# Moving the starts of the TensorE operands in SBUF: input tiles 320 elements apart, no gap between the two weight parts

**Profile.** The page is one execution under the profiler, slowest core; times in us unless marked ns, Lnnn a source line. Parts: engine busy times, 40 slices in busy tenths (PEclk is TensorE's granted clock), DMA queues, the critical chain, the costliest instruction groups (busy, mean ns, idle before and its releaser), DMA issues.

```text
span 1625.7 us, 33790 instructions
## 1 busy us (share of the span) xinstructions
PE 1613.0 (99%) x12606; PEld 1535.6 (94%) x12606; DVE 1185.9 (73%) x2000; ACT 910.8 (56%) x1501; POOL 315.6 (19%) x347
## 2 busy tenths in 40 slices
PE   9999999999999999999999999999999999999998
PEld 8898888899999998989999999999999898999998
DVE  7678888886655787868866657665568786887754
ACT  5567888854444566555544444444456665554543
POOL 1031222210002116424300010000103653520001
PEclk9999999999999999999999999999999999999999
DMA  8455999845555543435555555555545343565554
GB/s 290 141 186 190 334 349 368 297 151 173 175 173 177 163 154 119 142 109 165 189 174 175 173 170 181 171 177 171 179 159 176 120 156 120 180 196 189 183 184 139
DMA packets 88507, 301.59 MB, mean 186 GB/s; under 512 B 9553, under 2 KB 16721, under 8 KB 88017
## 3 DMA queue, kind: packets, MB, share of 16 engines
q1 hardware_dynamic: 84048, 295.93, 54.2%
q10 hardware_dynamic: 4352, 4.20, 0.9%
HBM read 298.74 MB, written 1.34 MB: 185 GB/s over the span
## 4 chain that ended last, share of the span: by engine, by line
PE 97%; DVE 1%; ACT 1%; DMA 0%; issue 0%; SPq 0%; DVEq 0%; ACTq 0%
PE PS L1160 25%; PE PS L1162 25%; PE PS L1161 25%; PE PS L1626 3%; PE PS L1625 3%; PE PS L1624 3%; PE PS L1806 1%; PE PS L1770 1%; PE PS L1780 1%; PE PS L1790 1%; PE PS L1810 1%; PE PS L1169 1%; PE PS L1570 0%; PE PS L1171 0%; PE PS L1170 0%; PE PS L1349 0%
## 5 line engine op out<-in xcount | busy, mean ns | idle before, releaser
L1969 DVE TENSOR_TENSOR w_lo<-raw,w_hi 128x1024 fp32r<-128x1024 f32 x486 | 611.2, 1262 | 200.1 <-ACT w_hi L614 139.7
L1160 PE MATMUL PS<-x_hi,w_hi 128*128 128x272 f32 (+1 forms) x2320 | 672.8, 290 | 3.0 <-DVE x_lo L1974 1.7
L1162 PE MATMUL PS<-x_hi,w_lo 128*128 128x272 f32 (+1 forms) x2320 | 662.8, 286 | 0.0
L1161 PE MATMUL PS<-x_lo,w_hi 128*128 128x272 f32 (+1 forms) x2320 | 660.9, 285 | 0.0
L1160 PEld LDWEIGHTS PS<-x_hi,w_hi 128*128 128x128 f32 x2320 | 437.0, 188 | 9.2 <-issue 4.5
L1161 PEld LDWEIGHTS PS<-x_lo,w_hi 128*128 128x128 f32 x2320 | 437.9, 189 | 0.3
L1162 PEld LDWEIGHTS PS<-x_hi,w_lo 128*128 128x128 f32 x2320 | 437.1, 188 | 0.0
L614 ACT ACTIVATE w_hi<-raw 128x1024 fp32r<-128x1024 f32 x326 | 339.9, 1054 | 140.5 <-PE PS L1162 124.7
L618 ACT ACTIVATE w_hi<-raw 128x1024 fp32r<-128x1024 f32 x160 | 169.8, 1061 | 224.1 <-PE PS L1162 224.1
L1160 PE MATMUL PS<-a_hi,w_hi 128*128 128x272 f32 (+1 forms) x1024 | 292.3, 285 | 0.0
L1162 PE MATMUL PS<-a_hi,w_lo 128*128 128x272 f32 (+1 forms) x1024 | 292.2, 285 | 0.0
(11 more groups left out here) (406 smaller groups left out, 1884.0 us busy)
## 6 DMA issues: line engine op xcount, KB each, us to landing
raw<-stream SPq DMA_DIRECT2D x486, 512.0 KB, 3.5
G<-stream SPq DMA_DIRECT2D x60, 512.0 KB, 5.4
biasB<-rpbz ACTq DMA_DIRECT2D x16, 256.0 KB, 3.8
G<-b1mats SPq DMA_DIRECT2D x2, 1024.0 KB, 7.3
raw<-stream SPq DMA_DIRECT2D x6, 256.0 KB, 6.0
h<-xT SPq DMA_DIRECT2D x4, 272.0 KB, 4.7
mat<-mats SPq DMA_DIRECT2D x1, 1080.0 KB, 5.0
out<-qk SPq DMA_DIRECT2D x3, 256.0 KB, 2.5
```

The lines of the kernel that those rows point to most:

```text
L1160: pe.matmul(ps, hi, rh, start=first, stop=False)
L1161: pe.matmul(ps, hi, rl, start=False, stop=False)
L1162: return pe.matmul(ps, lo, rh, start=False, stop=last)
L1969: dve.tensor_tensor(w_lo[:, slot, :], raw_at(n) if isinstance(n, int) else raw[:, slot, :], w_hi[:, slot, :].bitcast(F32), ALU.subtract).t ...
```

**Timings so far.**

- time, median of 3 runs: 1627.16 us (1625.73 to 1628.2)
- profiled execution, own time: 1627.5 us
- profiled execution, span: 1625.7 us
- PE busy: 1613.0 us, 99% of the span
- PE weight load busy: 1535.6 us, 94%
- DVE busy: 1185.9 us, 73%
- ACT busy: 910.8 us, 56%
- chain of work that ended last: 97% PE; 25% each on lines 1160, 1161 and 1162
- mean granted TensorE clock: 0.998 of full speed

**Reference program.**

```python
def swiglu(h, w_in, w_out):
    gate, up = jnp.split(h @ w_in, 2, axis=-1)
    return (jax.nn.silu(gate) * up) @ w_out

def second_block(...):
    for l in range(DEPTH_2):        # 2 layers, D_MODEL = 1024, D_FF = 2816, L = 272 tokens
        h = h + 0.5 * swiglu(rms_norm_2(h, ffn1_norm[l]), ffn1_w_in[l], ffn1_w_out[l])
        h = h + hybrid_mixer(rms_norm_2(h, mix_norm[l]), w_in[l], ...)
        h = h + 0.5 * swiglu(rms_norm_2(h, ffn2_norm[l]), ffn2_w_in[l], ffn2_w_out[l])
    return rms_norm_2(h, final_norm)[:, META:]
```

**Modification.** The kernel computes the same values with the same instructions in the same order; the places of tensors in SBUF change. The 64-byte gap between `w_hi` and `w_lo` goes, so all blocks of both weight parts start at 128 modulo 256 bytes (before, those of `w_lo` started at 192). The eight tiles of `x_hi` and of `x_lo` now lie 320 elements (1280 bytes) apart and all start at 192 modulo 256; before, they went through 192, 0, 64 and 128 in turn. The tiles of `a_hi` and `a_lo` stay 272 elements apart, but begin at 128 and 0 modulo 256 where they began at 192 and 64. The flat views of the four tensors follow the new pitch.

```diff
+X_PITCH, A_PITCH = L + 48, L + 0
...
         raw = sb("raw", [P, RING, BLK * P])
         w_hi = sb("w_hi", [P, RING, BLK * P], F32R)
-        sb("gap_w_lo", [P, 16])
         w_lo = sb("w_lo", [P, RING, BLK * P], F32R)
         h = sb("h", [P, KD, L])
-        x_hi = sb("x_hi", [P, KD, L], F32R)
-        x_lo = sb("x_lo", [P, KD, L], F32R)
-        a_hi = sb("a_hi", [P, FT, L], F32R)
-        a_lo = sb("a_lo", [P, FT, L], F32R)
+        sb("gap_x_hi", [P, 16])
+        x_hi_t = sb("x_hi", [P, KD, X_PITCH], F32R)
+        x_hi = x_hi_t[:, :, 0:L]
+        x_lo_t = sb("x_lo", [P, KD, X_PITCH], F32R)
+        x_lo = x_lo_t[:, :, 0:L]
+        sb("gap_a_hi", [P, 48])
+        a_hi_t = sb("a_hi", [P, FT, A_PITCH], F32R)
+        a_hi = a_hi_t[:, :, 0:L]
+        a_lo_t = sb("a_lo", [P, FT, A_PITCH], F32R)
+        a_lo = a_lo_t[:, :, 0:L]
...
-        a_hi_f, a_lo_f, x_hi_f, x_lo_f = (a[:, :, :].rearrange("p a b -> p (a b)") for a in (a_hi, a_lo, x_hi, x_lo))
+        a_hi_f, a_lo_f, x_hi_f, x_lo_f = (a[:, :, :].rearrange("p a b -> p (a b)") for a in (a_hi_t, a_lo_t, x_hi_t, x_lo_t))
```

**Estimate beforehand.** The prediction took TensorE's issue of matmuls to bound the kernel; 6,960 matmuls on x tiles, each changed by about 0 ns, summed to 0 us, so no change: 1626.5 us, range 1614 to 1637.

**After the run.** Run time stayed within half a per cent, up by 0.32%.

The changed kernel takes 1632.64 us (median of 8 runs, 1631.27 to 1633.2) where the kernel before takes 1627.3 us (median of 8). The ratio is 1.0032, with a 95% interval of 1.0022 to 1.0041: slower by 5.3 us. The profiled execution has a span of 1629.5 us at a mean granted clock of 0.998; it is the fastest of its eight, so the two profiles lie closer together (3.8 us) than the two medians.

A forecast was written before the change was run, and what follows sets the result against it.

The forecast's parts named there:

- what bounds the kernel: Wherever the change acts: TensorE's issue of matmuls, one every 125.4 ns from 800 to 1000 us; VectorE and ScalarE have slack.
- the starts cost nothing, so the sum is 0: Matmuls on x tiles: 6,960, each changed by about 0 ns whatever the moving tile's start, so 0 us.
- The row: PE timeline before, tiles 1 to 5: products 0.37 to 0.39 us apart; tile 4, at 192, claimed no dearer than 125.8 ns.
- no penalty to win back at w_lo's start: Low weights' matmuls: 286 ns each, no idle time before them, so the start at 192 shows no penalty.
- the way to slower: Products on x tiles: weight loads and moving reads collide in every one, 1.2 ns on 6,960 matmuls, 8 us, 1635 us; slower 0.23.
- The range: Whole kernel: 1614 to 1637 us, said to come from one ns either way on each x-tile matmul, 7 us.

The follow-up runs named there:

- the small kernel: Only the three-matmul products on resident operands, rest of the whole program left out, w_lo at eight places, x tiles both ways; a chunk takes 2,720 to 3,040 ns.

**Why the prediction was wrong.**

The kernel before takes 1627.3 us and the changed one 1632.64 us, 0.32% more. The prediction had said no change, 1626.5 us, and a 0.23 chance of slower; 1632.64 lies inside its range of 1614 to 1637, but the direction that it held likeliest is wrong.

**The main cause.** Starting `w_lo` at 128 instead of 192 modulo 256 bytes lengthened the distance between matmul starts on the x tiles. With only that undone in the changed kernel the time fell from 1632.64 to 1626.54 us; with only that done to the kernel before it rose from 1627.24 to 1631.68 us. All x tiles at one phase alone gave 1628.74 us (ratio 1.0008, 0.9999 to 1.0017). At 272 columns the two parts add up to more than their sum: 125.6 ns a matmul before, 126.1 with `w_lo` moved, 125.5 with x moved, 126.6 with both.

**Right: what bounds the kernel.** The prediction said that TensorE's issue of matmuls sets the time and that the change can act only through the time one of them takes with its weight load. From 800 to 1000 us PE is busy for all 200 us in both kernels, at full granted clock, with 1,595 matmuls before and 1,586 after. A kernel with nothing but such matmuls on resident operands gave the two pairings 125.6 and 126.7 ns, and the same when ScalarE, VectorE and the DMAs did the splitting work beside it. So the loss needs no other engine. The Trainium skill, SBUF — State Buffer, section "Who interferes with whom", says that TensorE never waits on another engine for SBUF; the equal 1,118 matmuls in 140 us, quiet and busy, agree.

**Wrong: the starts cost nothing, so the sum is 0.** This is the step that failed: the change per matmul on an x tile was put at about 0 ns and measured 0.79 ns (5.51 us on 6,960 matmuls). The zero rested on one product of three matmuls in the kernel before, whose moving tile starts at 192 as all x tiles do after the change. In that product `w_lo` still started at 192; in the changed kernel it starts at 128, and that is what costs. For the x tiles by themselves the conclusion came true: with `w_lo` left at 192, one phase takes 125.5 ns a matmul against 125.6 before, and over the whole trace of before that same tile's product averages 125.2 ns a matmul. The cost belongs to the pair of places. With only `w_lo` moved, the products on the even-numbered tiles of a chunk (counted from 0) take 124.8 to 125.2 ns a matmul and those on the odd-numbered ones 127.1 to 127.5, where before they took 124.9 to 126.6 and 124.8 to 126.8. The row was also too coarse: its starts are rounded to 10 ns, 3 ns a matmul, and as printed it put this product at 127 ns, above the mean of 125.8 and not at it.

**Wrong: no penalty to win back at w_lo's start.** The prediction read from the 286 ns listed for the matmuls with `w_lo` that its start at 192 was neutral. That start was the better one, and the 286 ns says nothing on it: it is 286 in the changed kernel too, since it is a modelled, overlapping duration.

**Size nearly right, by luck: the way to slower.** The one sentence on how the time could end slower named loads and reads whose starts coincide and that collide in every product, 1.2 ns on 6,960 matmuls, 8 us, 1635 us. Measured were 0.79 ns, 5.5 us and 1632.64 us. That the places of the load and of the read matter together was right. The rest was not: the 1.2 ns was the difference of two rounded readings, and equal starts are not what costs. In the changed kernel weights start at 128 and x tiles at 192, never at the same phase, while in the small kernel the x tiles and `w_lo` both at one start gave the lowest value at 272 columns, 124.4 ns. The Trainium skill, SBUF — State Buffer, same section, has TensorE read through two ports, one for the moving operand and one for the weights, and calls them independent; by that rule the time would have stayed. The runs disagree on the time: with nothing else running, the same matmuls take 124.4 to 126.7 ns by the place of `w_lo` and of the tiles alone. No run shows where in the engine or the memory the time goes.

**The range.** The prediction said that one nanosecond either way, 7 us, gives its range; 1614 to 1637 is wider than that. The measured time would lie inside 7 us as well.

**Not foreseen: the parts that go the other way.** Moving the a tiles and all behind them gave 1624.77 us instead of 1627.24 (ratio 0.9989, 0.998 to 0.9999), of which the trace puts 1.5 us on the 512-column matmuls of the experts. So the 5.3 us are a larger loss with a gain taken off: 6.1 us is what `w_lo` costs once the rest of the change is in.

**The 256-column matmuls.** In the traces those on x tiles took 1.25 us more with the whole change, 2.5 us more with `w_lo` alone, 3.0 with x alone and 1.35 with a alone, though that last kernel moves neither of their operands. These sums mix two things. In the profiles with x alone and with a alone the granted clock of the first 100 us was 0.97, in the three others 0.98, and part of these matmuls lie there. Among those that start after 300 us, with distances over 160 ns left out (1,872 matmuls in each kernel), the mean is 117.1 ns before, 118.1 with `w_lo` alone, 117.8 with x alone and 117.6 with the whole change. The small kernel has 117.2, 118.3, 117.8 and 117.8 ns for the same four pairings, so the whole kernel follows it here. With a alone the mean is 116.8 ns, 0.3 ns less than before.

**Open.** Why moving the a tiles takes 0.3 ns off the 256-column matmuls on x tiles and 1.5 us off those of the experts was not tried, nor why one phase with `w_lo` 64 bytes further than `w_hi` modulo 256 gives 124.4 ns in the small kernel and 125.5 ns in the whole one. `w_hi` was never moved, so no run tells whether the place of `w_lo` counts against the moving tile alone or against `w_hi` too.

**What to carry to other kernels.**

When matmuls with a fresh weight block each run back to back, the start address of the blocks that are loaded can count together with that of the tiles that move, and a 64-byte shift of one tensor can move the whole kernel by 0.3%. Judge it by the distances between starts, summed over thousands of matmuls, or by the count in a fully busy stretch; the listed durations do not show it, and a single chunk read to 0.01 us cannot. A row from a kernel in which one of the two operands still lies elsewhere says nothing on the pair. Compare the granted clock before two traces are compared by sums. Move one tensor at a time: here one part of the change lost 4.4 to 6.1 us while another gained 2.5.

**What the runs showed of the hardware.**

In the small kernel the period of a chunk of 24 matmuls was, after the first chunk of a stretch, the same to a nanosecond from chunk to chunk, and all periods stand a multiple of 13.33 ns apart. Divided by 24, in ns a matmul, by the distance of `w_lo` from `w_hi` modulo 512 bytes:

| x tiles, columns | 0 | 64 | 128 | 192 | 256 | 320 | 384 | 448 |
|---|---|---|---|---|---|---|---|---|
| turning, 272 | 126.1 | 125.6 | 125.6 | 126.1 | 126.1 | 125.6 | 125.6 | 126.1 |
| one phase, 272 | 126.7 | 124.4 | 125.6 | 126.7 | 126.7 | 125.6 | 125.6 | 126.7 |
| turning, 256 | 118.3 | 117.2 | 119.4 | 117.8 | 118.3 | 117.2 | 119.4 | 117.8 |
| one phase, 256 | 117.8 | 117.8 | 113.3 | 115.6 | 117.8 | 117.8 | 113.3 | 115.6 |

The rows repeat after 256 bytes, but for one value: one phase with 272 columns takes 124.4 at 64 and 125.6 at 320. The x tiles of the one-phase rows start 64 bytes further than `w_hi` modulo 256, so the columns 64 and 320 are those in which `w_lo` and the tiles start at the same phase: the lowest value at 272 columns, but not at 256. With all x tiles at one phase the place of `w_lo` is worth up to 2.2 ns at 272 columns and 4.4 ns at 256; with the tiles turning it is worth 0.6 and 2.2 ns (taken before rounding).
